# Moving the elementwise normalisation of a convolution module from VectorE to GpSimd

**Trace summary.** How to read it: one execution, slowest core, us unless ns; L and a number is a source line. 1 busy time by engine, 2 the same in 40 slices (tenths; PEclk the granted TensorE clock), 3 DMA queues, 4 the chain that set the end, 5 groups by cost and what they waited for, 6 DMA issues and landing times.

```text
span 3693.6 us, 52723 instructions; the slowest of 8 cores (3669.0 to 3693.6 us)
## 1 busy us (share of the span) xinstructions
PE 3170.8 (86%) x16576; PEld 1445.1 (39%) x16576; DVE 2127.6 (58%) x3464; ACT 1329.7 (36%) x2264; POOL 544.0 (15%) x1062
## 2 busy tenths in 40 slices
PE   3767688889898889999898898998899898989986
PEld 1323233344344434444343443444344343434432
DVE  4254573375844758356753758447583566736384
ACT  1333141342524425243433425244252343424251
POOL 2222111221011210212002210112102110021000
PEclk9878798999999999999999999999999999999998
DMA  7867799635445354545436354453546344363442
GB/s 193 211 153 212 222 213 233 197 109 192 139 160 171 118 179 137 191 152 182 140 126 220 109 193 140 154 184 117 181 137 197 134 150 159 124 210 107 167 142 91
DMA packets 183357, 604.64 MB, mean 164 GB/s; under 512 B 24753, under 2 KB 45361, under 8 KB 178994
## 3 DMA queue, kind: packets, MB, share of 16 engines
q1 hardware_dynamic: 139282, 435.71, 35.2%
q0 software_dynamic: 43808, 165.57, 17.8%
HBM read 525.95 MB, written 84.93 MB: 165 GB/s over the span
## 4 chain that ended last, share of the span: by engine, by line
PE 49%; DVE 18%; DMA 13%; issue 10%; SPq 4%; POOL 3%; ACT 2%; DVEq 0%; POOLq 0%; ACTq 0%
PE PS L477 19%; PE PS L554 8%; DVE FA L986 7%; PE PS L776 6%; PE PS L687 5%; SPq L1505 4%; DMA G2X<-HID 3%; PE PS L525 2%; DVE FA L983 2%; POOL SMALL L1334 2%; DVE RT L983 2%; PE PS L748 2%; DVE HR L986 2%; DMA WR<-w_ffn_up 2%; DMA w_ffn_up_bf<-WR 1%
## 5 line engine op out<-in xcount | busy, mean ns | idle before, releaser
L477 PE MATMUL PS<-HB,WR 128*128 128x512 bf16 x3072 | 704.4, 384 | 44.4 <-DMA WR<-w_in_bf 17.5
L477 PE MATMUL PS<-RTX,WR 128*128 128x512 bf16 x2816 | 632.8, 388 | 31.6 <-DMA WR<-w_ffn_up 18.7
L986 DVE SCALAR_TENSOR_TENSOR FA<-PS,PAR,FA 128x511 f32<-128x511 f32 x704 | 497.1, 744 | 113.7 <-ACT ZHT L956 92.7
L554 PE MATMUL PS<-WR,HB 128*128 128x512 bf16 x2048 | 474.6, 385 | 37.8 <-DMA WR<-w_in 34.5
L477 PEld LDWEIGHTS PS<-HB,WR 128*128 128x128 bf16 x3072 | 299.8, 99 | 413.5 <-issue 71.3
L477 PEld LDWEIGHTS PS<-RTX,WR 128*128 128x128 bf16 x2816 | 279.5, 100 | 383.0 <-issue 67.6
L954 ACT ACTIVATE FA<-PS,PAR 128x512 f32<-128x512 f32 x352 | 271.4, 781 | 163.6 <-PE PS L477 158.5
L776 PE MATMUL PS<-WR,HID 128*128 128x512 bf16 x1408 | 309.5, 381 | 11.6 <-DMA WR<-w_ffn_down 8.0
L554 PEld LDWEIGHTS PS<-WR,HB 128*128 128x128 bf16 x2048 | 201.8, 99 | 292.9 <-issue 61.9
L1332 POOL TENSOR_TENSOR SMALL<-SMALL,PAR 128x1 f32<-128x1 f32 x96 | 21.3, 222 | 1898.2 <-DVE SMALL L1013 1898.2
L983 DVE TENSOR_TENSOR RT<-PS,CS 128x512 f32<-128x512 f32 x256 | 166.4, 687 | 188.0 <-PE PS L477 177.7
(11 more groups left out here) (140 smaller groups left out, 3926.5 us busy)
## 6 DMA issues: line engine op xcount, KB each, us to landing
WR<-w_in_bf SPq DMA_DIRECT2D x280, 512.0 KB, 4.3
WR<-w_ffn_up_bf SPq DMA_DIRECT2D x154, 512.0 KB, 3.9
WR<-w_ffn_down_bf SPq DMA_DIRECT2D x77, 512.0 KB, 4.3
WR<-w_ret_o_bf SPq DMA_DIRECT2D x56, 512.0 KB, 5.2
GBT<-gbs POOLq DMA_DIRECT2D x24, 1024.0 KB, 8.1
WR<-w_in POOLq DMA_DIRECT2D x40, 512.0 KB, 15.1
w_in_bf<-WR SPq DMA_DIRECT2D x40, 512.0 KB, 10.9
XS<-x POOLq DMA_DIRECT2D x32, 512.0 KB, 7.6
```

The costliest lines, as they stand in the source:

```text
L477: ins = pe.matmul(out, lhsT=W[:, kt, cols], rhs=X[:, kt, sl], start=kt == 0, stop=kt == 7)
L554: ins = pe.matmul(bank(key)[:], lhsT=BB[:, 4 * c2 + k, tti * 128:(tti + 1) * 128], rhs=W[:, k, :], start=c2 == 0 and k == 0, stop=c2 == 1 ...
L986: return dve.scalar_tensor_tensor(out=out, in0=in0, scalar=scalar, in1=in1, op0=op0, op1=op1)
```

**Timings so far.**

| what | value |
|---|---|
| median of 3 runs | 3693.08 us (3684.62 to 4103.54) |
| the profiled execution's own time | 3695.74 us |
| its span on the slowest core, core 1 | 3693.6 us (other cores from 3669.0) |
| TensorE matmul busy | 3170.8 us, 86% |
| VectorE busy | 2127.6 us, 58% |
| ScalarE busy | 1329.7 us, 36% |
| GpSimd busy | 544.0 us, 15% |
| mean granted TensorE clock | 0.940 to 0.943 of full speed |
| chain that ended last | TensorE 49%, VectorE 18%, DMA 13%, issue 10%, GpSimd 3%, ScalarE 2% |

**Reference program.**

```python
h = layer_norm(x, ln0_g, ln0_b)
z = h @ w_in[i]
cv, cg, q, k, v, g, ga, gb = jnp.split(z, SPLIT_IDX, axis=-1)
u = cv * jax.nn.sigmoid(cg)
u = causal_depthwise_conv(u, conv_dw_w[i], conv_dw_b[i])
u = jax.nn.silu(layer_norm(u, conv_ln_g[i], conv_ln_b[i]))   # (u - mean) * 1/deviation: this work moves
y_conv = u @ w_conv_o[i] + b_conv_o[i]
...
r = chunk_retention(q, k, v, log_gamma)                      # 4 heads
r = head_group_norm(r, ret_gn_g[i]).reshape(bsz, seq, RET_V)
y_ret = (jax.nn.silu(g) * r) @ w_ret_o[i]
mix = jax.nn.sigmoid(ga + b_gate[i, 0]) * y_conv + jax.nn.sigmoid(gb + b_gate[i, 1]) * y_ret
h = layer_norm(DEEPNORM_ALPHA * h + mix @ w_out[i], ln1_g[i], ln1_b[i])
...                                                          # causal ConvFFN, gated input embedding, last norm
```

**Patch.** VectorE keeps only the reciprocal of the deviation. The sixteen 128 x 512 operations of each block that subtract the mean and multiply by the reciprocal are issued by GpSimd. There they stand behind `norms` and `next_x` of the same head; the subtractions of a head's tiles come first, then their multiplications. In block 0, where GpSimd also issues the loads of the weights, they stand between these loads.

```diff
-        c_norm, c_silu = sem("conv_norm"), sem("conv_silu")
+        c_mean, c_norm, c_silu = sem("conv_mean"), sem("conv_norm"), sem("conv_silu")
...
-            def conv_normalised(b, fs):
-                if fs[0] == 0:
-                    dve.wait_ge(ln_sd, b + 1)
-                    dve.reciprocal(out=ST[:, 1, :], in_=ST[:, 1, :]).then_inc(ln_rs, 1)
-                    dve.wait_ge(ln_rs, b + 1)
-                for f in fs:
-                    step(tt(FA[:, f, :], FA[:, f, :], ST[:, 0, :], ALU.subtract))
-                    settle()
-                    tt(FA[:, f, :], FA[:, f, :], ST[:, 1, :], ALU.mult).then_inc(c_norm, 1)
+            def conv_deviation(b):
+                dve.wait_ge(ln_sd, b + 1)
+                dve.reciprocal(out=ST[:, 1, :], in_=ST[:, 1, :]).then_inc(ln_rs, 1)
...
                     gate(h, 3)
                     if h < 3:
                         decay(h + 1)
-                        conv_normalised(b, ((0, 1, 2), (3, 4, 5), (6, 7))[h])
+                        if h == 0:
+                            conv_deviation(b)
...
+            def conv_normalised(b, h):
+                fs = ((0, 1, 2), (3, 4, 5), (6, 7))[h]
+                pool.wait_ge(ln_rs, b + 1)
+                for f in fs:
+                    pool.tensor_tensor(out=FA[:, f, :], in0=FA[:, f, :], in1=ST[:, 0, :], op=ALU.subtract).then_inc(c_mean, 1)
+                for f in fs:
+                    pool.wait_ge(c_mean, 8 * b + f + 1)
+                    pool.tensor_tensor(out=FA[:, f, :], in0=FA[:, f, :], in1=ST[:, 1, :], op=ALU.mult).then_inc(c_norm, 1)
...
                 if name == "w_in" and ci in (20, 22):
                     norms(0, ci // 2 - 10)
                     next_x(0, ci // 2 - 10)
+                    conv_normalised(0, ci // 2 - 10)
                 if name == "w_in" and ci == 33:
                     norms(0, 2)
                     next_x(0, 2)
+                    conv_normalised(0, 2)
...
                 for h in range(H):
                     norms(b, h)
                     next_x(b, h)
+                    if h < 3:
+                        conv_normalised(b, h)
```

**Forecast.** The prediction took VectorE to lead in the heads, with TensorE waiting for its rotations. Blocks 1 to 6 lose 15 us, block 0 loses and block 7 gains some 5 us: 3693 + 15 = 3708 us, range 3680 to 3745 us.

**Outcome.** The kernel now needs 3.1% more time.

The kernel after the change took 3802.35 to 3805.12 us, where the kernel before took 3684.62 to 3693.08 us. The ratio is 1.031, with a 95% interval of 1.028 to 1.034. That is some 110 us slower (3802.61 against 3693.08 us), outside the predicted range.

The account below looks back on a forecast made before the run.

Parts of the forecast that it names:

- VectorE leads behind heads 0 and 1: After heads 0 and 1, TensorE waits for VectorE's rotations; moving six operations of 4.29 us gives back up to 4.2 us each.
- three waits of TensorE for the rotation in head 2: In head 2, a TensorE wait of 1.84 us was read as one of three such waits for VectorE's rotation.
- head 3 pays: In head 3, `conv_out` begins 6.5 to 9.3 us later, as tiles 6 and 7 queue behind GpSimd's load.
- A wide GpSimd operation was bounded: Tiles 6 and 7: each operation bounded by one and two of VectorE's 0.69 us, so 2.8 to 5.6 us for four.
- the term for the collisions: After each of heads 0 and 1, GpSimd's new operations meet the rotations, which takes 1 to 2 us back.
- +2.5 us a block: Blocks 1 to 6 lose about 2.5 us each, collisions included, 15 us in all.
- The rival that was named: Wide GpSimd and two-SBUF-input VectorE operations exclude each other; heads 0 and 1 gain nothing, head 3 loses 12 us; 3775 us; chance 0.05.
- The terms for the ends: Block 0 loses some 5 us as GpSimd's weight loads move back; block 7, without next x, gains some 5 us.

**Why the prediction was wrong.**

**The main cause.** The kernel became some 110 us slower for two reasons. The larger is the place of tiles 6 and 7: GpSimd normalised them only behind its work for the next x, so the convolution's output product waited 10.15 us for the last SiLU in place of 1.59 us. With only these two tiles on GpSimd the kernel was 1.7% slower (1.5 to 1.9%), and with all tiles on GpSimd but these two ahead of the next x the stage of head 3 was 0.6 us shorter than before. Of the 101.4 us that blocks 1 to 6 lost, 63.7 lie there. The second is that in blocks 0 to 6 GpSimd's six wide operations, issued without a gap, kept one of VectorE's two-input operations of each rotation out to the end of the run: it took 7.5 to 8.4 us in place of 0.69 us. With only tiles 0 to 5 on GpSimd the kernel was 0.75% slower (0.5 to 1.0%), where the prediction had a gain from this part.

**That VectorE leads behind heads 0 and 1, and that its 4.29 us there are worth up to 4.2 us each, was about right.** With tiles 0 to 5 on GpSimd and the rotation reading one operand from PSUM (which leaves out a product) nothing collided, and the stages of heads 1 and 2 in block 4 became 4.1 and 3.7 us shorter; the kernel took 0.986 of the time of before (0.985 to 0.988). The same rotation without the move gave 1.001 (0.999 to 1.004). One reading was off: the prediction counted three waits of TensorE for the rotation in head 2 of block 4. There were two, of 1.63 and 1.84 us; the third, of 1.46 us, was for ScalarE.

**That head 3 pays was right, and so was its size but for the clock.** The product was predicted to begin 6.5 to 9.3 us later. Counted from the eight products ahead of it, it began 12.04 us in (2191.68 to 2203.72) where it had begun 3.48 us in (2126.21 to 2129.69), so 8.56 us later. A wide GpSimd operation was bounded by 0.7 and 1.4 us and took 1.25 us. Left out was what a wait of 10.15 us does to TensorE: the granted clock behind it was 0.53 where it had been 1.00, and the first eight products took 3.47 us in place of 1.89 us. These 1.6 us and the 8.56 us account for the 10.0 us by which the stage grew in block 4. The trace before already had such a case: behind the wait of 5.52 us in head 1 the granted clock was 0.52, and eight products took 3.62 us.

```profile
2073.35 3.62 PE L554 MATMUL PS<-WR,HB 128*128 128x512 bf16 x8
```

The Trainium skill, TensorE: Matmul & The Clock Gate, section "What's actually happening", says that the clock is at 1.2 GHz when the array has been idle and returns to 2.4 GHz with activity; the trace agrees with 0.53 behind the wait and 1.00 after the next products.

**The step that failed is the term for the collisions, "1 to 2 us back after each of heads 0 and 1".** It was taken from a GpSimd operation of 0.19 us that took 0.71 us beside one VectorE operation: two single operations met, and what was held was short. In the changed kernel one operation met six of 1.25 us that follow each other without a gap, and it was held until the last had ended: 7.83 - 0.69 = 7.1 us behind head 0, and 8.36 - 0.69 = 7.7 us behind head 1. So the two stages lost 2.7 and 3.5 us in block 4, where a gain of 2 to 3 us each had been counted. The term was mis-sized by about 6 us, twice in a block. Over blocks 1 to 6 this is the larger part of the miss: the prediction had +2.5 us a block and it was +16.9 us, of which heads 1 and 2 account for some 12 us of the difference and head 3 for some 3 us. With each multiplication behind its own subtraction, the three held operations behind head 0 lost 1.05, 0.71 and 0.71 us, 2.5 us together, much nearer to the 1 to 2 us of the prediction; that kernel took 3671.71 us, in a single execution, where the kernel before took 3689 to 3703 us on the same chip.

That the two would start together could be read from the trace before. Behind head 0, GpSimd had its last issue for the next x done at 2069.76, and VectorE's first difference began at 2069.88; both come behind the same normalised x.

```profile
2069.12 0.64 POOL L1357 DMA_DIRECT2D h_kept<-XS  x1 [1.95 <-DVE XS L986]
2069.88 0.69 DVE L983 TENSOR_TENSOR HID<-RT 128x512 bf16<-128x512 f32 x1
```

How long such a hold lasts could not be read there, and no run shows what makes it last. A run of six did not always do it: in block 7, the last, which has no next x, VectorE got in between GpSimd's operations with no gap between them. Each hold to the end of a run had two things in common, a transfer that GpSimd had issued directly ahead of the run, and a VectorE operation that began within 0.5 us of the run's start, before or after it. The holds that ended within the run had neither: no transfer directly ahead, and a VectorE operation that began 1.07 us or more behind the start. Which of the two decides stays open. The issue alone did not hold VectorE: in the trace before, a difference at 2102.89 took 0.69 us beside an issue of 0.54 us at 2102.76.

The Trainium skill, SBUF — State Buffer, section "SBUF: two separate sides", says that a VectorE operation with two SBUF inputs and a GpSimd operation that reads SBUF exclude each other, and that whichever starts first keeps the shared ports for the whole instruction. By that rule of one instruction a hold of at most 1.25 us each time would be estimated from the rows. The trace agrees on which operations are held (two SBUF inputs 7.83 us, one input from SBUF and one from PSUM 0.69 us). In block 7 it agrees on the length too, as the hold ended with the third GpSimd operation. In blocks 0 to 6 it doesn't: the hold outlasted six instructions, behind head 1 even for a VectorE operation that had begun 0.43 us ahead of them, and the measurement decides.

**The rival that was named, slower at 3775 us, had the right mechanism, but not its length.** It let the two engines shut each other out operation by operation, heads 0 and 1 gain nothing and head 3 lose 12 us. In fact heads 1 and 2 lost about 6 us a block and head 3 lost 10 to 11 us. It was given 0.05, too little for a mechanism that the rows had already shown between two operations.

**The terms for the ends are less sure.** Block 7 was predicted to gain 5 us and gained 4.5 us in its heads. Block 0 was predicted to lose 5 us; by the mean of the cores it lost 2.5 us, within the scatter between cores.

**What to carry to other kernels.**

When work moves to GpSimd, lay its instructions beside VectorE's in time: a VectorE operation with two SBUF inputs that starts together with an unbroken run of GpSimd operations can cost the whole run (7.8 us here), not one operation. Take one operand from PSUM where the arithmetic allows it, or order GpSimd's work so that each operation waits for the one before it: with the order of six operations alone changed, the head stages of blocks 1 to 6 took 616 in place of 670 us. And ask what stands ahead of the moved work in the new engine's queue: an engine with 15% busy time can still deliver 10 us late, because it sits waiting for something else first.

**What the runs showed of the hardware.**

A VectorE operation with two SBUF inputs was kept out through six back-to-back GpSimd operations (7.37 us), with no turn for VectorE between them; an idle time of some 0.15 us between two of them, where GpSimd waited for its own result, was enough to let VectorE in. That is not so for every run: in block 7, with no transfer issued directly ahead, VectorE got in between back-to-back operations, and its longest operation took 1.40 us. A wide GpSimd operation (128 x 512 float32, two SBUF inputs) took 1.25 us where VectorE takes 0.69 us. And a profile books such a hold as busy time of the held engine: VectorE's busy time rose by 22.6 us although it had lost 84.9 us of work, so a mean duration that doubles (693 to 1507 ns) for unchanged operations is the sign to look for.
